# One score product per head for both branches in the merged units of the first attention

### What does this kernel compute?

```python
SEQ, NSA_HEADS, NSA_GROUPS, HEAD_DIM = 512, 16, 4, 64
Q_BLOCK, SEL_BLOCK, SEL_TOP_N, WINDOW = 128, 64, 8, 512
...
def masked_softmax(s, mask):
    s = jnp.where(mask, s.astype(jnp.float32), -jnp.inf)
    m = jnp.max(s, axis=-1, keepdims=True)
    m = jnp.where(jnp.isfinite(m), m, 0.0)
    p = jnp.exp(s - m)
    return p / jnp.maximum(jnp.sum(p, axis=-1, keepdims=True), jnp.finfo(jnp.float32).tiny)
...
        s = jnp.einsum('bqgnd,bgqjd->bgnqj', qb, k_sel) * scale
        p = masked_softmax(s, mask_s)
        o_s = jnp.einsum('bgnqj,bgqjd->bqgnd', p.astype(v_sel.dtype), v_sel)
...
        s = jnp.einsum('bqgnd,bkgd->bgnqk', qb, kw) * scale
        p = masked_softmax(s, mask_w)
        o_w = jnp.einsum('bgnqk,bkgd->bqgnd', p.astype(vw.dtype), vw)
        o = gb[..., 0:1] * o_c + gb[..., 1:2] * o_s + gb[..., 2:3] * o_w
```

### What does the change do?

In `scores`, the loop over the branches goes. The key operand of a head takes the slices of all branches of the unit (`bs[0]` to `bs[-1]`) as a two-part stream, and the output is viewed in the same two parts. The columns of PSUM that are written are the same as before. Units with one branch have one part, and the same product as before.

```diff
@@ -1696,10 +1696,10 @@
                 it, i, bs = UNITS[v]
                 if v >= 2:
                     pe.wait_ge(exped, exps_until[v - 1])
-                for k, b in enumerate(bs):
-                    for h in range(2):
-                        half = slice(h * HD, (h + 1) * HD)
-                        last = nc.tensor.matmul(psS[:, v % 2, h, columns(i, k)], projT[half, it, i * P:(i + 1) * P], kz[half, b, it // 4, 0:(i + 1) * P], start=True, stop=True)
+                for h in range(2):
+                    half = slice(h * HD, (h + 1) * HD)
+                    keys = kz[half, bs[0]:bs[-1] + 1, it // 4, 0:(i + 1) * P]
+                    last = nc.tensor.matmul(psS[:, v % 2, h, 0:width(v)].rearrange("p (k c) -> p k c", k=len(bs)), projT[half, it, i * P:(i + 1) * P], keys, start=True, stop=True)
                 last.then_inc(scored, 1)
```

### What did one profiled run look like?

The page is one execution under the profiler, slowest core; times in us unless marked ns, Lnnn a source line. Parts: engine busy times, 40 slices in busy tenths (PEclk is TensorE's granted clock), DMA queues, the critical chain, the costliest instruction groups (busy, mean ns, idle before and its releaser), DMA issues. The chain is left out here.

```text
span 3116.6 us, 65881 instructions
## 1 busy us (share of the span) xinstructions
PE 2819.3 (90%) x27701; PEld 2095.6 (67%) x27701; DVE 1501.2 (48%) x2620; ACT 919.9 (30%) x1633; POOL 325.3 (10%) x462
## 2 busy tenths in 40 slices
PE   7999999999999999999888996875889999897796
PEld 5867778887667788889665663553567876564463
DVE  5668578632774433349754221214696654221123
ACT  2256432221573222224632000004432333000002
POOL 2125211000500000000000000002023330000001
PEclk9999999999999999999999998996999999999998
DMA  9730267542323233423129999995123128999997
GB/s 289 208 82 2 55 203 236 155 112 72 87 60 100 79 102 89 115 86 96 75 97 410 415 425 426 426 426 189 55 62 86 43 68 348 426 425 427 426 425 297
DMA packets 380340, 638.98 MB, mean 205 GB/s; under 512 B 92700, under 2 KB 329921, under 8 KB 345801
## 3 DMA queue, kind: packets, MB, share of 16 engines
q1 hardware_dynamic: 341785, 560.04, 49.3%
q0 software_dynamic: 17056, 51.63, 4.6%
q10 hardware_dynamic: 21264, 23.88, 2.2%
HBM read 611.06 MB, written 24.38 MB: 204 GB/s over the span
## 5 line engine op out<-in xcount | busy, mean ns | idle before, releaser
L2811 PE MATMUL moe_ps<-moe_ring,moe_scratch 128*32 128x256 f32 x4448 | 281.5, 404 | 84.8 <-DMA moe_ring<-in_moe_w_gu 75.5
L3013 DVE TENSOR_TENSOR moe_scratch<-masks_b,moe_ps 128x128 f32<-128x128 f32 x102 | 39.5, 387 | 627.3 <-ACT masks_b L2869 627.3
L2811 PEld LDWEIGHTS moe_ps<-moe_ring,moe_scratch 128*32 128x32 f32 x4448 | 169.8, 115 | 186.2 <-issue 89.9
L527 PE MATMUL chain_ps<-ffn_xhi,ffn_whi 128*128 128x512 f32 x704 | 274.6, 390 | 2.5 <-DVE ffn_xlo L1000 1.6
L529 PE MATMUL chain_ps<-ffn_xhi,ffn_wlo 128*128 128x512 f32 x704 | 274.2, 389 | 0.0
L528 PE MATMUL chain_ps<-ffn_xlo,ffn_whi 128*128 128x512 f32 x704 | 274.2, 389 | 0.0
L2796 PE MATMUL moe_ps<-xT,causal 128*32 128x256 f32 x3296 | 206.6, 390 | 0.0
L2869 ACT ACTIVATE masks_b<-moe_ps 128x128 f32<-128x128 f32 x102 | 28.3, 277 | 480.7 <-PE moe_ps L2811 478.7
L2796 PEld LDWEIGHTS moe_ps<-xT,causal 128*32 128x32 f32 x3296 | 125.9, 114 | 61.2 <-issue 10.8
L2821 PE MATMUL moe_ps<-moe_ring,moe_scratch 128*32 128x256 f32 x2272 | 137.2, 380 | 17.9 <-issue 17.7
L527 PEld LDWEIGHTS chain_ps<-ffn_xhi,ffn_whi 128*128 128x128 f32 x704 | 132.2, 188 | 31.4 <-issue 2.6
(11 more groups left out here) (852 smaller groups left out, 6201.8 us busy)
## 6 DMA issues: line engine op xcount, KB each, us to landing
moe_ring<-in_moe_w_gu SPq DMA_DIRECT2D x78, 2048.0 KB, 37.5
moe_ring<-in_moe_w_down SPq DMA_DIRECT2D x40, 2048.0 KB, 36.7
da_moe_units<-in_moe_w_gu SPq DMA_DIRECT2D x24, 2048.0 KB, 40.3
rw_AR<-in_moe_w_gu SPq DMA_DIRECT2D x24, 2048.0 KB, 40.7
ffn_came<-in_ffn_w_in SPq DMA_DIRECT2D x88, 512.0 KB, 5.3
da_moe_units<-in_moe_w_down SPq DMA_DIRECT2D x12, 2048.0 KB, 27.6
rw_AR<-in_moe_w_down SPq DMA_DIRECT2D x12, 2048.0 KB, 37.6
ffn_out_w<-in_ffn_w_out SPq DMA_DIRECT2D x16, 1408.0 KB, 7.1
```

What stands on the lines that cost most here:

```text
L527: nc.tensor.matmul(out, high, self.xhi[k], start=(k == 0), stop=False)
L2811: last = nc.tensor.matmul(psGU[j * BLK:(j + 1) * BLK].rearrange("p (g a n) -> p g a n", g=2, a=2), xbT[:, k], cols[:, j], start=(k == 0), ...
L3013: V.tensor_tensor(h.rearrange("p (a m i) -> p a i m", a=2, m=2), gated.rearrange("p (a i m) -> p a i m", a=2, m=2), psU.rearrange("p (a i ...
```

### How long did it take before?

| | |
|---|---|
| median of 3 runs | 3116.44 us (3114.58 to 3117.71) |
| the profiled execution | 3118.44 us, its span 3116.6 us |
| granted TensorE clock, mean | 0.963 of full speed |
| TensorE matmul busy | 2819.3 us (90%), 27701 instructions |
| TensorE weight load busy | 2095.6 us (67%), overlapping the matmuls |
| VectorE / ScalarE / GpSimd busy | 1501.2 / 919.9 / 325.3 us |
| first to last score product of the attention | 201.7 to 343.7 us |

### What did the forecast say?

The prediction took the attention to be bound by TensorE's column stream and the VectorE and ScalarE steps waiting on it. Both terms were zero; 3116.4 us less 0.5 us gave 3116 us, within 3112 to 3119.5 us.

### What happened to the run time?

The kernel needs nearly the same time, 0.20% more.

The change made the kernel slower by 0.2%: 3122.81 us in the median of 20 runs (3118.98 to 3127.64) against 3116.70 us in 20 runs of the kernel before. The ratio is 1.0020, with a 95% interval of 1.0014 to 1.0027. The loss is 6.1 us. The profiled execution took 3122.55 us, its span is 3120.8 us.

A forecast was written before the change was run, and what follows sets the result against it.

The forecast's parts named there:

- What bounds the score products: First attention, merged units: the stream of columns sets the time, not the number of products; both terms, loads and product starts, zero.
- The sum granted 0.5 us of gain: Whole kernel: 3116.4 us less at most 0.1 us for each of 16 merged units (1.6 us), put at 0.5 us.
- One rival: First attention: all 64 removed loads exposed at 187 ns, 12 us gone, 3104.5 us; faster by over 0.2% had chance 0.08.
- The other: First attention: two-part key operand breaks the stream, 0.28 us per 64 merged records, 18 us added, 3134 us; slower: 0.06.
- Nothing else moves: Outside the score products: places in PSUM, the waits and the work after them stay, so no time changes there.

### Why was the prediction wrong?

The prediction was 3116 us, within 3112 to 3119.5 us, with a chance of 0.86 for a time within 0.2% of before and 0.06 for one slower by more; the time was 3122.81 us, a ratio of 1.0020. The main cause: the change moved TensorE's instruction fetches against the program, and two of them fell into transfers that TensorE waits for, which cost 3.8 and 2.3 us.

**What bounds the score products: right.** The prediction read from equal pairs of rows that columns, not the number of products, set their time, and that the removed weight loads were hidden. In the changed kernel four records of 512 columns took 1.13 us, as eight of 256 had, and four of 256 took 0.70 us against 0.71 us for eight of 128. A pair of heads took 18.34 us against 18.36 us, the stage 153.0 us against 153.1 us. The sum granted 0.5 us of gain, for which it had no row, and they were not to be seen.

**The rivals.** One rival had every removed weight load exposed, which would have made the stage 12 us shorter (3104.5 us). The other had the stream of the merged product break between the two branches' keys, which would have made the stage 18 us longer (3134 us). Neither happened. The second had the right sign for the total, but for a reason that the trace doesn't bear out.

**The step that failed: "Nothing else moves".** The prediction put everything outside the score products at nothing. Something did move: the phase of TensorE's instruction fetches, that is, where in the program they fall. The change takes 128 instructions (64 loads and 64 matmuls) out of a program that is fetched in packets of 16,384 bytes, one for about 256 instructions, so that every fetch behind the change came half a block later in the program. A fetch took 0.88 to 1.6 us in the traces of the two kernels, and where one stood ahead of the last packets of a transfer, these came 1.7 to 1.8 us after all others. Two transfers that are waited for were hit. In the WKV stage (the recurrence of the RWKV mixer, over 2000 us behind the change) a store that is loaded back half-way took 5.4 us to land instead of 3.8 us, which made TensorE wait 2.6 us instead of 0.4 us and then run for about 3.5 us at a granted clock of 0.52 (3.8 us lost). At the end of the second mixture of experts the last packet of gate and up weights came 1.7 us late behind a fetch (2.3 us lost). These 6.0 us are the measured 6.1 us.

That this is the main cause was shown by taking it away and by making it without the change. With 64 filler matmuls (and their weight loads) put back at the attention's start, the kernel with merged products took 3116.18 us, the time of before. With the same 64 added to the kernel with the old products, it took 3123.41 us. With 64 put back only between the two places, it took 3120.63 us: in its trace the second loss is gone and the first still there. About 1.4 us of the first time is no proof, since the narrow filler also kept the clock up in the attention; the second has the same filler, and the 7.2 us between the two are free of that.

The trace of before held the signs. The part of the page on DMA queues lists an instruction queue with 184 packets and 3.01 MB, which is about 16,384 bytes in each. The Trainium skill, page "Runtime: NRT & Kernel Launch", section "Instruction fetch mechanics", calls the cost of crossing such a block mostly hidden. For TensorE's own pace in the attention the runs agree (18.34 and 18.36 us for a pair of heads). What the fetches cost here fell on a store of another queue (1.6 us more to landing), and through it on TensorE. That the change would hit two transfers, and not miss them or free some, could not be read from its size alone, so that a loss, rather than a gain or nothing, was chance; the range of 3112 to 3119.5 us left too little room for it.

What stays open: one execution of each kernel was traced, so the two terms (3.8 and 2.3 us) are those of single executions, and in the pair with the same filler they were 4.1 and 1.2 us. That the fetch and the late packets share one DMA engine is read from times and counts, since the records don't name the engine. Why traces differ by up to 3 us ahead of the first changed instruction was not followed.

### What carries over to other kernels?

In these kernels a change of TensorE's instruction count by half a block shifted every later fetch of its program, and 0.2% of the time came from there and not from what was changed. So where two kernels differ by as little, compare traces at fixed instructions and look where the offset jumps, before the change itself is judged. Put filler of the same number of instructions back, and put the same filler into the kernel before; the pair separates the two. Compare the padded kernels with each other, since filler can move the clock by itself (1.4 us here). Where a store is waited for and loaded back at once, or a last piece of weights ends a stage, leave it some slack: one fetch made such a transfer 1.6 to 1.8 us later here.

### What did the runs show of the hardware?

- A fetch packet of 16,384 bytes took 0.96 us in the median (0.88 to 1.6 us in the traces before and after, up to 2.1 us with the filler), longer than a weight packet of the same size (0.61 us in the median). Behind one, the sixteenth completion write of a store of 512 KB came 1.8 us after the other fifteen.
- In the straight code of the WKV stage a fetch came every 4.5 us, for about 256 records of TensorE. The page "DMA: Bandwidth & Descriptors" of the Trainium skill, section "Queues, rings and completion order", says that a DMA engine takes turns between queues packet by packet. The trace fits this: the last eight packets of the store follow right behind the fetch.
- In the changed kernel's WKV stage an idle time of 2.6 us was followed by 3.5 us at a granted clock of 0.52, and a wait that was 2.2 us longer cost 3.8 us. In the run with filler ahead of the second mixture's experts alone, 2.6 us of idle time were followed by a granted clock of 0.53 from 2459.6 to 2466.8 us.
- 72 filler matmuls of 32 columns in the place of 8 of 512 columns made the attention 1.4 us shorter (151.6 against 153.0 us): the granted clock, which fell to 0.50 for 3.4 us behind the wide filler, stayed at 1.00 behind the narrow one.
